# Normalising retention heads in two parts within the attention chunks, and a new tile order in the last chunk

## The chip, the cores and the metric

The kernel runs on the 8 cores of one Trainium2 chip, in one launch. The metric is the time of the slowest core in device microseconds. The cores exchange nothing: each has its own 128 prompt frames and 4 sample frames, and computes for itself whatever it needs of the other frames' keys, values and states. Matrix products run on TensorE (PE in the profile), whose results lie in eight banks of PSUM; VectorE (DVE), ScalarE (ACT) and GpSimd (POOL) do the rest, and SyncE (SP) issues all transfers, in order.

## The reference, cut to what matters

```python
h  = rms_norm(x, norm1);  z = h @ w_in            # 1024 -> 8 groups of 512, and a tail of 72
q_r, k_r = rope(...);     q_a, k_a = rope(...)    # 4 retention heads x 128, 8 attention heads x 64
o, s_new = retention_chunkwise(q_r, k_r, v_r, s0) # causal decay, carried state
# retention_output, for each of the 4 heads
mu  = mean(o);  var = mean((o - mu) ** 2)         # over the head's 128 columns
on  = (o - mu) * rsqrt(var + 1e-6) * gn_gain
y_r = silu(g_r) * on
y_a = sparse_attend(q_a, k_a, v_a, top 256 keys by the indexer's scores)   # softmax over them
x   = x + concat([y_r, y_a]) @ w_out              # 1024 x 1024
x   = x + relu(rms_norm(x, norm2) @ w_up) ** 2 @ w_down
y   = rms_norm(x, norm_final)
```

x has 1024 prompt frames and 32 sample frames. The outputs also hold the rotated keys, the values and the new retention states.

## The kernel before, in words

All engines walk through one list of items, `TL`, which `timeline()` writes out. Each engine handles the items that concern it, in the order of the list; semaphores connect them. `product(item)` appends a dense product and advances a clock by one. `later(n, item)` places an item once n more products have been appended. So one change of a number in a `later` moves work on all engines that take part in the item, SyncE's transfers among it.

The input projection is cut in chunks of 256 columns. The chunk `("A", p)` gives keys and values of one pair of attention heads, `("R", h)` keys and values of one retention head. Each is done for nine tiles of frames: seven of other cores (0 to 6), the core's own (`T_OWN`, 7) and the sample (`T_SMP`, 8). A full tile is 24 matmuls (L1253): weights and frames are split in a high and a low part, three passes over eight blocks. The sample tile needs one product of all its weights at the chunk's start (`sm`, L1300) and a short product of two matmuls for its rows (`picked_rows`, L1265). These products take three PSUM banks in turn (`TILE_USES`), freed when ScalarE has copied them into one of four tile buffers (`z_tiles`, L956). GpSimd rotates the keys (L778 to L780), ScalarE and VectorE write their high and low halves (`ahl`; VectorE's are L788 and L789), TensorE turns them (`kt`, L1405), and ScalarE copies the turned keys out. Cached keys of the sample (`cache`, four tiles) are loaded into the same tile buffers. A tile buffer is free when its low half is done and, for the own and the sample tile, when its keys and values have been written out.

In chunk A the tiles come in the order 0 to 6, own, sample. After a pair's chunk come the pair's attention steps, among the next dense products: three steps `qk` (scores, L1427; VectorE adds the mask, L1787; ScalarE's exponential, L1117), `tr` (probabilities turned, L1272, copied by ScalarE, their low half by VectorE, L1801), `pv` (times the values, L1458 and L1463; ScalarE's copy of half the sums and VectorE's sums, L1811 to L1815). For the last pair the dense products are the eight blocks of `part`: seven eighths of the output product for one block of 128 output columns each, 14 matmuls (L1524), which VectorE adds to x (L1883). The last eighth needs the last pair, and comes as `("O", 0..3)` (L1533). Then follow the up and down projections (L1244).

A retention head is finished by `rf1` (own keys turned; ScalarE copies them, L956, with two weighted copies), `rf2` (scores and state products, L1490 and L1492; VectorE, L1829 to L1837) and `rf3` (outputs, L1503 and L1504; VectorE copies them to `heads_out` and takes mean and variance, L1845 to L1849), one product apart. After all four heads, `("rn", 0)` takes the reciprocal of the variances on VectorE and its root on ScalarE (L1150), which needs a load of ScalarE's table; `("rn", 1)` subtracts the mean and scales, eight instructions on VectorE (L1865), and multiplies by the gate, two instructions (L1870). Then `("mix", 0)` turns the four heads on TensorE (L1272, eight turns), VectorE copies them with the gain to `x_mixed` (L1876) and ScalarE copies the three finished pairs beside them. All of `part` waits for that.

```python
elif kind == "mix":                               # VectorE, before
    dve.wait_ge(gain_in, 16)
    dve.wait_ge(mix_turned, 1)
    for cols, src in ((slice(0, P), ps[:, 0, :]), (slice(P, OWN), ps[:, 2, 0:4 * OWN_S])):
        ...
```

## Time and profile before

| | us |
|---|---|
| median of two runs (573.48 and 594.75) | 584.11 |
| the profiled execution | 571.34 |
| its span on the slowest core, 7 | 569.4 |
| TensorE busy in it | 510.0 (90%) |
| VectorE, ScalarE, GpSimd busy | 244.5, 220.2, 217.2 |

The span goes from the first to the last instruction of a core. The rows below are of core 7 where they don't name another. A row of the order in time shows the start, the length, the engine, the line and what the instruction writes and reads; "x14" means fourteen instructions in one piece, whose lengths overlap a little; in brackets stands how long the engine was idle before it and what ended that. PEclk is the granted clock of TensorE: 1.00 is 2.4 GHz, 0.50 is 1.2 GHz.

### The profile page before, as it was taken

The numbers are of one execution on the slowest core, as the hardware profiler recorded it, in microseconds if no ns is written. First come the engines' busy times: TensorE is split into PE (matmuls) and PEld (weight loads), VectorE is DVE, ScalarE is ACT, GpSimd is POOL, SyncE is SP. The second block draws the span as 40 slices with busy tenths as digits, with TensorE's granted clock in tenths as the row PEclk, the third lists the DMA queues.
The fourth block names the chain that finished last, engine by engine and source line by source line (L and its number), as shares of the span: only waits on it lengthen the run. The fifth ranks groups of instructions, "written<-read, shape, count | busy, mean of one in ns | idle before, by whom it ended". The sixth has DMA issues, their size and how long they took to land.

```text
span 569.4 us, 10287 instructions; the slowest of 8 cores (558.9 to 569.4 us)
## 1 busy us (share of the span) xinstructions
PE 510.0 (90%) x3905; PEld 463.2 (81%) x3905; DVE 244.5 (43%) x602; ACT 220.2 (39%) x528; POOL 217.2 (38%) x370
## 2 busy tenths in 40 slices
PE   3647989689999899999989999999799999999994
PEld 2334967579989699889858969989688999999993
DVE  1385477999999203423344343223535311100002
ACT  3537567443452515533665464324532211100002
POOL 0453154897887755636654545223300000000000
PEclk9977989887888878878899999999879999999998
DMA  8968301202120220221042120072098999985001
GB/s 249 306 191 252 111 6 72 75 1 78 36 87 2 75 75 0 75 79 34 26 150 74 43 96 2 1 230 59 12 314 315 289 306 355 374 294 195 1 1 39
DMA packets 20848, 70.88 MB, mean 124 GB/s; under 512 B 4240, under 2 KB 11288, under 8 KB 14144
## 3 DMA queue, kind: packets, MB, share of 16 engines
q1 hardware_dynamic: 20800, 70.22, 37.6%
q8 instruction: 32, 0.52, 0.4%
q14 instruction: 16, 0.13, 0.1%
HBM read 68.44 MB, written 1.76 MB: 123 GB/s over the span
## 4 chain that ended last, share of the span: by engine, by line
PE 75%; DVE 6%; ACT 5%; issue 5%; POOL 5%; DMA 4%; SPq 1%; ACTq 0%; POOLq 0%; DVEq 0%
PE psum L1253 34%; PE psum L1244 20%; PE psum L1272 3%; DMA idx_score<-in_xT_other 3%; PE psum L1324 2%; PE psum L1427 2%; PE psum L1524 2%; PE psum L1458 2%; POOL w_split L1204 2%; PE psum L1300 2%; PE psum L1405 1%; DVE x_split L1695 1%; PE psum L1393 1%; PE psum L1373 1%; DVE w_split L1701 1%
## 5 line engine op out<-in xcount | busy, mean ns | idle before, releaser
L1253 PE MATMUL psum<-w_split,x_split 128*128 128x256 f32 x1344 | 184.1, 299 | 0.0
L1253 PEld LDWEIGHTS psum<-w_split,x_split 128*128 128x128 f32 x1344 | 176.9, 209 | 1.3 <-ACT ret_own_kv L956 0.5
L956 ACT ACTIVATE z_tiles<-psum,rms 128x256 f32<-128x256 f32 (+1 forms) x64 | 30.2, 472 | 110.7 <-PE psum L1253 107.3
L1204 POOL TENSOR_TENSOR w_split<-w_raw,w_split 128x256 fp32r<-128x256 f32 x76 | 58.7, 805 | 32.4 <-ACT w_split L956 32.0
L778 POOL TENSOR_TENSOR rope_tmp<-z_tiles,sin 128x128 f32<-128x128 f32 (+1 forms) x64 | 31.3, 489 | 96.4 <-ACT z_tiles L956 95.2
L1244 PE MATMUL psum<-h,w_late 128*128 128x132 f32 x512 | 58.3, 277 | 0.0
L1244 PEld LDWEIGHTS psum<-h,w_late 128*128 128x128 f32 x512 | 58.2, 191 | 0.0
L1244 PE MATMUL psum<-u,w_late 128*128 128x132 f32 x512 | 57.8, 276 | 0.0
L1244 PEld LDWEIGHTS psum<-u,w_late 128*128 128x128 f32 x512 | 57.7, 190 | 0.0
L1253 PE MATMUL psum<-w_split,own_split 128*128 128x256 f32 x336 | 48.3, 306 | 7.9 <-DVE w_split L1701 5.3
L1253 PEld LDWEIGHTS psum<-w_split,own_split 128*128 128x128 f32 x336 | 45.7, 213 | 9.3 <-issue 9.3
L1590 DVE TENSOR_SCALAR_CACHE_REDUCE mask_bias<-idx_score,select_state 128x1024 bf16<-128x1024 f32 (+1 forms) x35 | 43.6, 1250 | 1.2
L780 POOL TENSOR_TENSOR z_tiles<-z_tiles,rope_tmp 128x128 f32<-128x128 f32 (+1 forms) x64 | 32.0, 499 | 5.0
L779 POOL TENSOR_TENSOR z_tiles<-z_tiles,cos 128x128 f32<-128x128 f32 (+1 forms) x64 | 31.4, 491 | 5.0
L788 DVE TENSOR_TENSOR att_k_split<-z_tiles,att_k_split 128x128 fp32r<-128x128 f32 (+1 forms) x39 | 14.1, 362 | 40.5 <-ACT att_v_split L956 40.4
L1670 DVE SCALAR_TENSOR_TENSOR u_relu<-psum,rstd_mid 128x264 f32<-128x264 f32 x16 | 6.9, 433 | 46.2 <-PE psum L1244 45.8
L1909 DVE TENSOR_TENSOR x<-psum,x 128x264 f32<-128x264 f32 x4 | 1.7, 433 | 55.9 <-PE psum L1244 55.9
L956 ACT ACTIVATE w_split<-w_raw 128x2048 fp32r<-128x2048 f32 (+1 forms) x14 | 25.4, 1812 | 0.0
L1175 ACT ACTIVATE x_sq<-psum 128x768 f32<-128x768 f32 (+3 forms) x4 | 2.4, 588 | 58.5 <-PE psum L1272 58.5
L960 ACT ACTIVATE u<-u_relu 128x264 f32<-128x264 f32 x16 | 6.8, 423 | 46.5 <-DVE u_relu L1670 46.5
L1787 DVE CUSTOM_DVE_ANT_0 att_probs<-psum,mask_bias 128x1024 f32<-128x1024 f32 (+1 forms) x12 | 12.6, 1050 | 28.0 <-PE psum L1427 28.0
L1801 DVE TENSOR_TENSOR att_pT<-psum,att_pT 128x512 fp32r<-128x512 f32 (+2 forms) x24 | 11.8, 505 | 22.8 <-ACT att_pT L956 22.8
(224 smaller groups left out, 749.2 us busy)
## 6 DMA issues: line engine op xcount, KB each, us to landing
w_late<-in_w_chunks SPq DMA_DIRECT2D x36, 1024.0 KB, 11.1
w_raw<-in_w_chunks SPq DMA_DIRECT2D x15, 1024.0 KB, 5.8
x_in_more<-in_xT_other SPq DMA_DIRECT2D x5, 512.0 KB, 10.3
heads_out<-in_x_other SPq DMA_DIRECT2D x4, 512.0 KB, 6.8
x_rows<-in_x_other SPq DMA_DIRECT2D x3, 512.0 KB, 6.6
w_raw_more<-in_w_chunks SPq DMA_DIRECT2D x1, 1024.0 KB, 14.3
idx_score<-in_xT_other SPq DMA_DIRECT2D x2, 512.0 KB, 11.7
z_tiles<-in_cache_k_att SPq DMA_DIRECT2D x16, 64.0 KB, 1.9
```

The lines of the kernel that those rows point to most:

```text
L778: chain(eng.tensor_tensor(b, exchanged(v), s, ALU.mult))
L779: chain(eng.tensor_tensor(flat_d, flat_x, tab(c, r, 2 * heads, half), ALU.mult))
L780: return eng.tensor_tensor(dst, dst, tmp, ALU.add)
L788: eng.tensor_tensor(ks[0:r, n % KS, :, 1, :].bitcast(F32R), z[:, 0, :, :], ks[0:r, n % KS, :, 0, :], ALU.subtract)
L956: return act.activation(out, in_, ACT.Copy, scale=scale)
L1204: ins = pool.tensor_tensor(lo, raw(c)[:, i, 0:w], hi.bitcast(F32), ALU.subtract)
L1244: ins = pe.matmul(banks[:, b, 0:OWN], w[:, k, b * P:(b + 1) * P], moving(k), start=first and k == 0, stop=last and k == KT - 1)
L1253: ins = pe.matmul(ps[0:r, bank, 0:w], tile_split(t, a, k), halves[:, b, k, 0:w], start=q == 0, stop=q == len(passes) - 1)
L1272: return pe.transpose(out, src, ident[0:r, 0:r])
L1590: return dve.tensor_scalar(view(bias, k), view(score, k), one(thr, k).bitcast(F32), float(KMAX - TOPK[k]), op, ALU.add, accum_out=one(cnt, k))
L1787: dve.tensor_tensor_reduce(pr[0:m, n % 2, 0:w], scores[0:m, 0:w], bias[0:m, BASE[k]:BASE[k] + w], 1.0, 3e38, ALU.add, ALU.min, low[0:m, n: ...
L1801: ins = dve.tensor_tensor(pT[0:kr, 1, j:j + nt, 0:LINES[k]], src, pT[0:kr, 0, j:j + nt, 0:LINES[k]].bitcast(F32), ALU.subtract)
```

## The change

The retention heads are finished earlier: heads 0 and 1 within attention chunk 1 and its surroundings, head 2 within chunk 2, head 3 within chunk 3. Heads 0 to 2 are normalised and gated within chunk 2, head 3 within chunk 3 (`NORMED`). Their turning, `("mix", 0)` and `("mix", 1)`, moves into chunk 3: three heads after its second tile, the last head after its last tile. The turned heads lie in the three banks of the products, and ScalarE instead of VectorE copies them to `x_mixed`, scaled by the gain, one head at a time. The tiles of chunk 3 come in the order 0, 1, sample, 2, 3, 4, own, 5, 6 (`LAST_ORDER`). The last pair's attention steps are due later: the first scores after the fourth block of `part`. VectorE's addition of a block to x becomes an item of its own, `px`, due 3.5 products later; block b from the fifth on waits for the addition of block b - 4, as before.

```diff
+LAST_ORDER = [0, 1, T_SMP, 2, 3, 4, T_OWN, 5, 6]
+NORMED = (range(0, RET_HEADS - 1), range(RET_HEADS - 1, RET_HEADS))
...
-        for n, (qk, tr, pv) in enumerate(((2, (4, 5), (5, 6)), (3, (6, 7), (7, 8)), (6, (8,), (9,)))):
+        steps = ((2, (4, 5), (5, 6)), (3, (6, 7), (7, 8)), (6, (8,), (9,)))
+        if p == PAIRS - 1:
+            steps = ((3.9, (5, 5.6), (5.5, 6.5)), (4.9, (6.6, 7.6), (7.5, 8.6)), (5.7, (8.7,), (8.8,)))
+        for n, (qk, tr, pv) in enumerate(steps):
...
     split_later(("Q", 6))
-    finish(0, 5)
+    finish(0, 2)
+    finish(1, 5)
...
-    finish(1, 8)
+    finish(2, 4)
+    later(6.2, ("rn", 0, 0))
+    later(7.2, ("rn", 0, 1))
     chunk("A", 2)
     split_later(("A", 3))
     attention(2)
     chunk("R", 3)
     later(1, ("load", CHUNK_NO[("O", 1)]))
     later(2.5, ("load", CHUNK_NO[("O", 3)]))
-    finish(2, 1)
-    finish(3, 4)
-    later(6.2, ("rn", 0))
-    later(7.2, ("rn", 1))
-    chunk("A", 3)
+    later(2.2, ("mix", 0))
+    finish(3, 3)
+    later(5.2, ("rn", 1, 0))
+    later(6.2, ("rn", 1, 1))
+    later(9.2, ("mix", 1))
+    chunk("A", 3, LAST_ORDER)
     attention(3)
     tl += [("x1",), ("load", FIRST_O + RAW - 1)]
-    product(("mix", 0))
     for b in range(KT):
+        later(3.5, ("px", b))
         product(("part", b))
     settle()
...
-TILE_USES = places("tail", "R", "A", "Q", "pt", "sm")
+TILE_USES = places("tail", "R", "A", "Q", "pt", "sm", "mix")
...
-                elif kind == "rn" and item[1] == 0:
-                    act.wait_ge(n_rec, 1)
-                    act.activation(rs[:, 2, 0, :], rs[:, 1, 0, :], ACT.Sqrt)
-                    act.activation(rs[0:OWN_S, 2, 1, :], rs[0:OWN_S, 1, 1, :], ACT.Sqrt).then_inc(n_rstd, 1)
+                elif kind == "rn" and item[2] == 0:
+                    part = head_cols(item[1])
+                    act.wait_ge(n_rec, item[1] + 1)
+                    act.activation(rs[:, 2, 0, part], rs[:, 1, 0, part], ACT.Sqrt)
+                    act.activation(rs[0:OWN_S, 2, 1, part], rs[0:OWN_S, 1, 1, part], ACT.Sqrt).then_inc(n_rstd, 1)
                 elif kind == "mix":
-                    act.wait_ge(mix_turned, 1)
-                    act.wait_ge(y_att, STEP[(PAIRS - 1, 0)])
-                    for k in range(2):
-                        ins = copy(xm[:, 4:7, QC[k]], pairs_out(k))
-                    ins.then_inc(mix_act, 1)
+                    act.wait_ge(mix_turned, item[1] + 1)
+                    act.wait_ge(gain_in, 16)
+                    for i, h in enumerate(NORMED[item[1]]):
+                        ins = copy(xm[:, h, :], ps[:, (TILE_USES[item] - 1) % 3, i * OWN:(i + 1) * OWN], gcol[:, h:h + 1])
+                    ins.then_inc(z_read, 1)
+                    if item[1] == 0:
+                        act.wait_ge(y_att, STEP[(PAIRS - 1, 0)])
+                        for k in range(2):
+                            ins = copy(xm[:, 4:7, QC[k]], pairs_out(k))
+                        ins.then_inc(mix_act, 1)
...
-                    pe.wait_ge(z_read, len(TILE_USES))
-                    pe.wait_ge(y_ret, 2)
-                    for f in range(4):
-                        turn(ps[:, 0, f * P:(f + 1) * P], y[:, 0, f * P:(f + 1) * P], P)
-                        ins = turn(ps[:, 2, f * OWN_S:(f + 1) * OWN_S], y[0:OWN_S, 1, f * P:(f + 1) * P], OWN_S)
+                    n = TILE_USES[item] - 1
+                    bank_ready(n)
+                    pe.wait_ge(y_ret, 2 * item[1] + 2)
+                    for i, f in enumerate(NORMED[item[1]]):
+                        turn(ps[:, n % 3, i * OWN:i * OWN + P], y[:, 0, f * P:(f + 1) * P], P)
+                        ins = turn(ps[:, n % 3, i * OWN + P:(i + 1) * OWN], y[0:OWN_S, 1, f * P:(f + 1) * P], OWN_S)
                     ins.then_inc(mix_turned, 1)
...
-                    pe.wait_ge(mix_dve, 1)
+                    pe.wait_ge(z_read, len(TILE_USES))
...
-                elif kind == "rn" and item[1] == 0:
+                elif kind == "rn" and item[2] == 0:
+                    heads = head_cols(item[1])
                     for k in range(2):
-                        ins = dve.tensor_scalar(rs[0:M[k], 0, k, :], mv[0:M[k], k, :, 1], EPS, None, ALU.add)
+                        ins = dve.tensor_scalar(rs[0:M[k], 0, k, heads], mv[0:M[k], k, heads, 1], EPS, None, ALU.add)
                     chain(ins)
                     for k in range(2):
-                        ins = dve.reciprocal(rs[0:M[k], 1, k, :], rs[0:M[k], 0, k, :])
+                        ins = dve.reciprocal(rs[0:M[k], 1, k, heads], rs[0:M[k], 0, k, heads])
                     ins.then_inc(n_rec, 1)
                 elif kind == "rn":
-                    dve.wait_ge(n_rstd, 1)
+                    dve.wait_ge(n_rstd, item[1] + 1)
                     for k in range(2):
                         m = M[k]
-                        for h in range(RET_HEADS):
+                        for h in NORMED[item[1]]:
                             part = y[0:m, k, h * P:(h + 1) * P]
                             ins = dve.tensor_scalar(part, part, mv[0:m, k, h, 0:1], rs[0:m, 2, k, h:h + 1], ALU.subtract, ALU.mult)
                     chain(ins)
                     dve.wait_ge(silu_done, 1)
+                    heads = head_cols(item[1])
                     for k in range(2):
-                        part = y[0:M[k], k, 0:GROUP]
-                        dve.tensor_tensor(part, part, gate[0:M[k], k, :], ALU.mult).then_inc(y_ret, 1)
-                elif kind == "mix":
-                    dve.wait_ge(gain_in, 16)
-                    dve.wait_ge(mix_turned, 1)
-                    for cols, src in ((slice(0, P), ps[:, 0, :]), (slice(P, OWN), ps[:, 2, 0:4 * OWN_S])):
-                        w = cols.stop - cols.start
-                        ins = dve.tensor_tensor(xm[:, 0:4, cols], src.rearrange("p (k c) -> p k c", k=4),
-                                                gcol[:, :].rearrange("p (k a) -> p k a", a=1).broadcast_to([P, 4, w]), ALU.mult)
-                    ins.then_inc(mix_dve, 1)
-                elif kind == "part":
+                        part = y[0:M[k], k, heads.start * P:heads.stop * P]
+                        dve.tensor_tensor(part, part, gate[0:M[k], k, heads.start * P:heads.stop * P], ALU.mult).then_inc(y_ret, 1)
+                elif kind == "px":
                     b = item[1]
-                    dve.wait_ge(product, PRODUCTS[item])
+                    dve.wait_ge(product, PRODUCTS[("part", b)])
                     dve.wait_ge(x1_in, 16)
                     dve.tensor_tensor(x1[:, b, :], ps[:, PART_BANKS[b % 4], 0:OWN], x1[:, b, :], ALU.add).then_inc(x1_part, 1)
                 elif kind == "O":
```

## Rows read from the trace of the kernel before

**Rows 1.** Spans and granted clock of the cores: the slowest.
```profile
core 7: 569.4 us, clock 0.901
```

**Rows 2.** Window: length, busy PE, PEld, DVE, ACT, POOL, then PEclk, DMA share, GB/s.
```profile
408.80:418.60 9.80, 8.68 (x36) 7.97 (x36) 2.89 (x8) 4.15 (x9) 0.45 (x1) 0.50 0.62 192
```

**Rows 3.** Order in time, TensorE, from chunk 3's end to the output product.
```profile
406.20 0.61 PE L1405 MATMUL psum<-ident_r,att_k_split 128*128 128x128 f32 x4 [2.18 <-ACT att_kT L956]
407.12 1.76 PE L1272 MATMUL psum<-consts,heads_out 128*128 128x128 f32 x8 [0.30 <-ACT z_tiles L956]
...
409.90 3.42 PE L1524 MATMUL psum<-x_mixed,w_late 128*128 128x132 f32 x14 [0.60 <-DVE x_mixed L1876]
...
414.06 2.05 PE L1427 MATMUL psum<-att_kT,att_qT 128*128 128x512 f32 x4 [0.52 <-issue]
415.90 3.15 PE L1524 MATMUL psum<-x_mixed,w_late 128*128 128x132 f32 x14
...
419.23 1.20 PE L1427 MATMUL psum<-att_kT,att_qT 128*128 128x512 f32 x4
420.26 1.74 PE L1524 MATMUL psum<-x_mixed,w_late 128*128 128x132 f32 x14
...
424.33 0.71 PE L1458 MATMUL psum<-att_pT,att_v_split 128*128 128x256 f32 x4 [0.31 <-DVE att_pT L1801]
424.88 0.60 PE L1272 MATMUL psum<-consts,att_probs 128*128 128x128 f32 x4
...
426.95 0.74 PE L1458 MATMUL psum<-att_pT,att_v_split 128*128 128x256 f32 x4
...
433.31 0.74 PE L1458 MATMUL psum<-att_pT,att_v_split 128*128 128x256 f32 x4
...
436.15 0.78 PE L1458 MATMUL psum<-att_pT,att_v_split 128*128 128x8 f32 x5
...
438.73 0.38 PE L1533 MATMUL psum<-x_mixed,w_late 128*128 128x132 f32 x1 [1.01 <-DVE x_mixed L1815]
```

**Rows 4.** Normalisation at chunk 3's end: groups, 396 to 410 us; table load in time.
```profile
L1865 DVE TENSOR_SCALAR heads_out<-heads_out,ret_mv,ret_rs 128x128 f32<-128x128 f32 (+1 forms) x8 | 2.9, 424 | 0.0
...
L1870 DVE TENSOR_TENSOR heads_out<-heads_out,gate 128x512 f32<-128x512 f32 (+1 forms) x2 | 1.3, 683 | 0.0
...
397.26 1.28 ACT L1150 ACT_TABLE_LOAD   x1
...
398.56 0.20 ACT L1150 ACTIVATE ret_rs<-ret_rs 128x4 f32<-128x4 f32 x1
```

**Rows 5.** Order in time, ScalarE: a head's finish; the own tile's copy.
```profile
385.05 0.30 ACT L956 ACTIVATE att_probs<-psum 128x160 f32<-128x160 f32 x1
385.24 0.68 ACT L956 ACTIVATE att_probs<-ret_own_kv,consts 128x128 f32<-128x128 f32 x2
...
405.31 0.47 ACT L956 ACTIVATE z_tiles<-psum,rms 128x256 f32<-128x256 f32 x1 [3.08 <-DVE att_v_split L789]
```

**Rows 6.** SyncE: the own keys' issue; landing of all cache loads (L901).
```profile
407.61 0.34 SPq L895 DMA_DIRECT2D out_k_att_prompt<-z_tiles  x1
...
DMA to landing us min/median/max: 1.8/2.0/3.2
```

**Rows 7.** VectorE: last instruction of a head's sums; the additions to x (line L1883).
```profile
429.01 0.28 DVE L1815 TENSOR_TENSOR x_mixed<-heads_out,psum 64x128 f32<-64x128 f32 x1
...
L1883 DVE TENSOR_TENSOR x<-psum,x x8: 285/295/296, 415.4 to 436.3; 128x132 f32<-128x132 f32 x8
```

**Rows 8.** Windows of core 0 about two short pauses of TensorE.
```profile
235.00:237.00 2.00, 1.07 (x7) 0.56 (x7) 1.37 (x2) 1.22 (x5) 2.00 (x3) 1.00 0.00 0
237.00:242.00 5.00, 4.80 (x47) 3.76 (x46) 1.92 (x10) 2.07 (x6) 1.32 (x2) 1.00 0.31 85
293.00:295.00 2.00, 0.68 (x6) 0.47 (x5) 0.69 (x1) 2.00 (x4) 0.00 (x0) 1.00 0.27 111
295.00:301.00 6.00, 6.00 (x40) 5.74 (x38) 2.47 (x7) 2.17 (x6) 4.61 (x6) 0.72 0.00 0
```

## What the change is predicted to do, and why

> **What bounds the kernel now.** I read the spans of the cores first [rows 1]. All eight cores do the same kind of work; the slowest in this execution is core 7 with 569.4 us. TensorE is busy for 510.0 us of the 569.4 (90%), in the order written out by hand, so a change pays only where TensorE stands still or runs at its lower clock. The execution took 571.34 us, 1.94 us more than the span. I make the sum against that. The median of the runs shown is 584.11 us, from two runs 21 us apart, 12.8 us (2.2%) above the profiled one; it says how widely executions lie, and no term is taken from it.
>
> Next the windows of granted clock, then TensorE alone in order of time, from the end of the last attention chunk to the rest of the output product. The place that the change is about is plain there. After the last 24-matmul tile TensorE waits 2.18 us for a copy of turned keys, then 0.30 us for the copy of the last tile, turns the four retention heads (1.76 us), and waits 0.60 us for VectorE's scaled copy [rows 3]. The granted clock falls behind this pause: from 408.8 to 418.6 it is 0.50, the lower level of 1.2 GHz [rows 2]. The first two blocks of the output product take 3.42 and 3.15 us there; the later ones take 1.74. The first score product takes 2.05 us, the second 1.20 [rows 3]. So the pause costs 3.1 us of standing and about 4.4 us of slow work (3.42 + 3.15 - 2 x 1.74 = 3.1, 2.05 - 1.20 = 0.85, an estimated 0.45 for the key turns beside them). With the 0.5 us before the first score product, that is 8.0 us, and it is all that the change can get.
>
> Why the pause is there: VectorE spends 2.9 us in eight subtract-and-scale instructions and 1.3 us in two gate products in one piece [rows 4]. The low halves of two key tiles queue behind it, ScalarE's copy of the own tile waits 3.08 us for a free buffer [rows 5], and the copies of turned keys queue behind that one.
>
> **The change, part by part.**
> Removed: the 8.0 us, if nothing takes their place. Each turn of a head now lies between dense products and costs the same time as before. The last piece of normalisation shrinks to one head of four, about a quarter of 2.9 + 1.3 us, so 1.1 us on VectorE, which four tile buffers cover.
>
> Head finishes move one stage forward, one more in chunk 1, one fewer in chunk 3. The work is equal. I cost it at nothing, since before they lie between 3.1 us products; if a cover is gone it is 0.5 us.
>
> Three heads normalised in chunk 2. The two steps stand there exactly where the old ones stood in chunk 3, after its sixth and seventh tile, with the same sixth and seventh tile's copies behind them. The block on VectorE is three quarters long: 0.75 x (2.9 + 1.3) = 3.15 us for 4.2. Old wait 2.18 us, less 1.0, leaves **1.2 us** of new waiting of TensorE at the end of chunk 2. The ends are 0 (the weight split behind it lets ScalarE catch up) and 2.2. Chunk 2 also gets one more table load of ScalarE, since the square root is now taken twice with an exponential between. It takes 1.28 us [rows 4]; the old step in chunk 3 had one too, so it is inside the 2.18 already. A longer hold of ScalarE there would lengthen the wait by as much.
> The load starts right behind the copy ahead of it and the square root starts right behind the load [rows 4]. The Trainium skill's page "ScalarE: Activation LUTs", section "What ACT_TABLE_LOAD costs", puts some 1.38 us of draining on top of a load of 1283 ns. The load's length agrees with the row and the draining does not show. By the page the new wait would be an estimated 2.6 us and the time an estimated 577 us. The sum goes by the row.
>
> The sample tile moves to third place in chunk 3. It is one short product (two matmuls), and the finish of head 3 counts products: its first step is now ahead of that short product and its second right behind. The second waits for ScalarE's copy and two weighted copies. Before, a 3.1 us tile lay between. ScalarE can begin on the heads 1.5 us after the tile, when TensorE has turned them; three head copies and the pairs' two take an estimated 1.3 us (from 0.3 for a copy of 160 columns, 0.47 for one of 256), and the finish copies 1.0 us [rows 5], so it is done at 3.8. TensorE has its turns and the short product, 2.5 us: **1.3 us** of waiting, ends 0 and 2.
>
> The own tile moves ahead of the last two. SyncE issues its keys and values only once rotated, 2.3 us after ScalarE's copy began [rows 5, 6], and the load of the last cache tile is now queued behind those two issues on the SyncE queue. It lands 2.0 us after its issue [rows 6], so some 5.6 us after the own product; ScalarE's in-order queue holds the last tiles' copies behind it (2.4 us of copies up to the last head's), TensorE reaches the output product at 8.0 us. I take **0.8 us**, ends 0 and 1.5. VectorE's copy of the heads is gone, ScalarE's has the same place at the end.
>
> The attention of the last pair is due later. This is the term that decides. Before, seven of the eight blocks lay between its steps and TensorE waited only 0.31 us there and 1.01 us at its end [rows 3]. Now four blocks stand ahead of its first score product, and four are left to fill a chain of three steps. Step by step:
> - First probabilities. From the second score product's end (420.4) to the first value product (424.33) VectorE and ScalarE need 3.9 us [rows 3]. TensorE has one turn group and one block for it, 2.2 us. Wait 1.7.
> - The eighth block now waits for the fourth addition, which VectorE does behind the head's sums. They end 2.3 us after the value product began (426.95 to 429.29), and the addition takes 0.3 [rows 3, 7]. TensorE has 1.1 us of work. Wait 1.5.
> - Second head, second half: from its turns to its value product 2.07 us (424.88 to 426.95), of which 0.45 is the turns [rows 3]. No block is left. Wait 1.6.
> - The sample step: 2.84 us from value product to value product (433.31 to 436.15) [rows 3], 1.1 us of work. Wait 1.7.
> - The rest of the output product needs all eight additions, and the last two now stand behind the last sums: 0.5.
> Together 7.0 us, less the 0.31 of now: **6.7 us**. Ends: 4 (if one wait hides another) and 8.
>
> Late weights start earlier, since the last tile no longer is the one whose rotation SyncE waits for. TensorE waits for no weights there before, so nothing.
>
> Sum: -8.0 + 1.2 + 1.3 + 0.8 + 6.7 = **+2.0 us** at full clock.
>
> The clock. Pauses of this size sometimes cost it. On core 0 TensorE was busy 0.68 us of 293 to 295 and the granted clock was 0.72 on average over the next 6 us; in 235 to 237 it was busy 1.07 us and the clock stayed at 1.00 [rows 8]. The four waits in the attention are of that order and close together. If the clock falls in their midst, two blocks (up to 1.7 us each) and the short products on the chain are stretched: up to 6 us. If it falls only behind the last of them, little work is left on the chain. I take 2 us. Sum **+4 us**: 571.3 + 4 = 575.5 us.
>
> **The rivals.**
> (a) The pause goes and the four blocks suffice, as the waits in the attention overlap with VectorE's and ScalarE's backlog less than I count. Then -8.0 + 1.2 + 1.3 + 0.8 + 1 = -3.7: 567.5 us. For it: the change puts a score product between blocks, and the first step does run beside block five and six. Against it: the 3.9 and 2.84 us of the chain are rows.
> (b) Slower by more: the clock falls twice more, at the end of chunk 2 and in the middle of the last attention. Two slow stretches replace one. It decides from a pause of some 1.3 us among short instructions on [rows 8]. Price: 2.0 + 3 (one stretch as in 295 to 301) + 6 = +11: 582 us.
> (c) The change doesn't do what it says: the last head's normalisation is still late, since ScalarE is held by the cache tile, and the pause before the output product stays 2 us with the fall of the clock. Then +2.0 + 1.2 + 4.4 = +7.6: 579 us. The 4.4 is the present slow work, which would come back.
>
> **How the numbers follow.** Forecast (+4, own range 0 to +7) 0.55; (a) 0.17; (b) 0.16; (c) 0.12. A measurement of this kernel can tell about 2% (11.4 us) from no change. No case is faster than that; half of (b) is slower by it. With some room for the spread of executions: faster 0.03, within 2% 0.86, slower 0.11. The range goes from (a), 567.5, less 2, to (b), 582, and on the upper side takes in part of the spread of executions, whose median lay 12.8 us above the profiled one: 565 to 590.
>
> **What would show it.** Right: TensorE goes from the last 24-matmul tile to the first block in about 2 us, with the clock at 1.00; the first four blocks take 1.74 each; between the first score product and the rest of the output product stand four waits of 1.5 to 1.7 us; a wait of about 1.2 us at the end of chunk 2 and one for ScalarE's copies behind the sample tile. Wrong: the attention runs without these waits (then (a)), or the 0.50 clock stays ahead of the first block (then (c)). I would be wrong altogether if another stage moved, above all the dense stages after the output product, where TensorE waits for nothing now.

## The result, and the profile after

The changed kernel takes **604.73 us** (median of 12 runs, 592.11 to 608.18); beside it, on the same chip, the kernel before took 590.33 us (10 runs, 571.49 to 605.0). The ratio is **1.0427** (95% interval 1.0268 to 1.0586): slower. The forecast was 575.5 us, within 2% of before.

In part of the executions of either kernel some pairs of cores (0 and 1, 2 and 3, and so on) run for a long stretch at a granted clock of 0.81, and a median holds such executions while a ratio leaves the worst of them out. The profiled execution (601.88 us) has such pairs. Spans and mean granted clock of five of its cores:

```profile
core 0: 564.7 us, clock 0.946
core 1: 571.8 us, clock 0.937
core 2: 599.9 us, clock 0.862
...
core 6: 592.1 us, clock 0.903
core 7: 588.0 us, clock 0.905
```

Cores 0 and 2 do the same work and lie 35 us apart. Core 0 shows what the schedule does, core 2 what sets the time.

**Core 0: the schedule.** TensorE's order in time, from the finish of head 3 to the output product; each row with a bracket is a wait. It answers to [rows 3].

```profile
377.99 0.61 PE L1509 MATMUL psum<-ret_qT,att_probs 128*128 128x128 f32 x4 [1.04 <-ACT att_probs L969]
...
399.65 0.42 PE L1291 MATMUL psum<-consts,heads_out 128*128 128x128 f32 x2
400.32 0.61 PE L1424 MATMUL psum<-ident_r,att_k_split 128*128 128x128 f32 x4 [0.24 <-ACT att_kT L969]
401.61 1.81 PE L1544 MATMUL psum<-x_mixed,w_late 128*128 128x132 f32 x14 [0.68 <-ACT x_mixed L969]
...
416.09 0.71 PE L1477 MATMUL psum<-att_pT,att_v_split 128*128 128x256 f32 x4 [1.58 <-DVE att_pT L1821]
...
422.36 1.81 PE L1544 MATMUL psum<-x_mixed,w_late 128*128 128x132 f32 x14 [1.41 <-DVE x L1897]
...
426.56 0.74 PE L1477 MATMUL psum<-att_pT,att_v_split 128*128 128x256 f32 x4 [1.48 <-DVE att_pT L1821]
...
429.39 1.29 PE L1477 MATMUL psum<-att_pT,att_v_split 128*128 128x8 f32 x5 [1.62 <-DVE att_pT L1821]
...
433.64 3.86 PE L1553 MATMUL psum<-x_mixed,w_late 128*128 128x132 f32 x16 [1.63 <-DVE x L1897]
```

The pause of 3.1 us ahead of the first block has shrunk to 0.24 + 0.68 us, and the block takes 1.81 us where it took 3.42. In its place stand one wait of 1.04 us and five of 1.4 to 1.6 us. Behind the last ones the clock is lower. Windows of this core (length, busy time and count of each engine, PEclk, DMA share, GB/s):

```profile
399.00:409.00 10.00, 9.07 (x77) 8.64 (x77) 2.39 (x9) 6.21 (x19) 3.01 (x6) 1.00 0.83 327
428.00:435.00 7.00, 3.98 (x17) 3.89 (x18) 2.31 (x13) 0.29 (x3) 0.00 (x0) 0.52 0.00 0
435.00:442.00 7.00, 7.00 (x49) 7.00 (x48) 3.29 (x9) 2.98 (x5) 0.00 (x0) 0.75 0.87 334
442.00:561.00 119.00, 115.18 (x1022) 114.30 (x1020) 12.13 (x29) 9.97 (x27) 0.00 (x0) 1.00 0.61 198
```

The stretch at 0.50 that [rows 2] shows ahead of the first block now lies at the very end of the attention and the start of the dense stages (rest of the output product, up and down projections). Core 0 needs 564.7 us, where the same core needed 560.2 before.

**Core 2: what sets the time.** The same stretches there:

```profile
441.00:452.00 11.00, 8.22 (x49) 8.13 (x50) 5.30 (x21) 3.14 (x6) 0.00 (x0) 0.69 0.33 109
452.00:596.20 144.20, 140.48 (x1036) 139.41 (x1034) 12.11 (x29) 10.01 (x28) 0.00 (x0) 0.81 0.51 174
```

From 452.0 us to the end of the dense stages the granted clock is 0.81, for 144.2 us. That window starts a little earlier in the work than the one of 119.0 us on core 0, so the two lengths can't be set against each other; the two projections alone can. In the page's costliest groups they take 138.7 us on core 2:

```profile
L1263 PE MATMUL psum<-u,w_late 128*128 128x132 f32 x512 | 69.5, 309 | 0.0
...
L1263 PE MATMUL psum<-h,w_late 128*128 128x132 f32 x512 | 69.2, 308 | 0.0
```

On core 0 the same groups take 116.4 us (57.8 + 58.6), and on the slowest core of the kernel before, where their line is L1244, 116.1 us:

```profile
L1244 PE MATMUL psum<-h,w_late 128*128 128x132 f32 x512 | 58.3, 277 | 0.0
...
L1244 PE MATMUL psum<-u,w_late 128*128 128x132 f32 x512 | 57.8, 276 | 0.0
```

The stretch at 0.81 costs core 2 some 22 to 23 us in the projections. The other 12 of its 35 us it had lost before them: its rest of the output product starts at 446.00 us, that of core 0 at 433.64. Before the change the window of the dense stages read

```profile
442.70:565.60 122.90, 118.86 (x1054) 117.97 (x1052) 12.55 (x31) 11.75 (x29) 0.00 (x0) 1.00 0.63 210
```

That core's mean clock of 0.901 [rows 1] came from elsewhere: from 121 to 281 us its clock is 0.79, on core 0 it is 0.95. So a long stretch near 0.81 exists before too, but there it lies in a stage where TensorE waits for others, and pairs that have it alone are 6 to 9 us later than the others. The changed kernel's core 2 has this one as well (0.79 from 119.5 to 281.1 us).

### The profile page after: what moved, and what is told of

Read it like the earlier page. It is cut to its first block, busy times and chain, and to the rows that moved or that the text cites. A ratio compares the mean times of both kernels' runs of the same rounds, so it can differ in the third digit from the quotient of the medians.

```text
span 599.9 us, 10301 instructions; the slowest of 8 cores (564.7 to 599.9 us)
## 1 busy us (share of the span) xinstructions
PE 531.6 (89%) x3905; PEld 484.7 (81%) x3905; DVE 241.8 (40%) x606; ACT 222.3 (37%) x535; POOL 221.1 (37%) x370
## 4 chain that ended last, share of the span: by engine, by line
PE 69%; POOL 9%; DVE 6%; ACT 6%; issue 5%; DMA 4%; SPq 1%; ACTq 0%; POOLq 0%; DVEq 0%
PE psum L1272 26%; PE psum L1263 23%; POOL w_split L1223 3%; PE psum L1291 3%; DMA idx_score<-in_xT_other 3%; PE psum L1343 2%; PE psum L1446 2%; PE psum L1544 2%; PE psum L1477 2%; PE psum L1319 1%; POOL z_tiles L793 1%; PE psum L1424 1%; POOL z_tiles L792 1%; POOL rope_tmp L791 1%; DVE x_split L1715 1%
## 5 line engine op out<-in xcount | busy, mean ns | idle before, releaser
L1272 PE MATMUL psum<-w_split,x_split 128*128 128x256 f32 x1344 | 186.3, 301 | 0.0
L1263 PE MATMUL psum<-u,w_late 128*128 128x132 f32 x512 | 69.5, 309 | 0.0
L1263 PEld LDWEIGHTS psum<-u,w_late 128*128 128x128 f32 x512 | 69.4, 223 | 0.0
L1263 PE MATMUL psum<-h,w_late 128*128 128x132 f32 x512 | 69.2, 308 | 0.0
L1263 PEld LDWEIGHTS psum<-h,w_late 128*128 128x128 f32 x512 | 69.0, 221 | 0.0
L792 POOL TENSOR_TENSOR z_tiles<-z_tiles,cos 128x128 f32<-128x128 f32 (+1 forms) x64 | 33.8, 528 | 5.0
L801 DVE TENSOR_TENSOR att_k_split<-z_tiles,att_k_split 128x128 fp32r<-128x128 f32 (+1 forms) x39 | 12.5, 321 | 36.1 <-ACT att_v_split L969 36.0
```

What stands on the lines that cost most here:

```text
L792: chain(eng.tensor_tensor(flat_d, flat_x, tab(c, r, 2 * heads, half), ALU.mult))
L801: eng.tensor_tensor(ks[0:r, n % KS, :, 1, :].bitcast(F32R), z[:, 0, :, :], ks[0:r, n % KS, :, 0, :], ALU.subtract)
L1263: ins = pe.matmul(banks[:, b, 0:OWN], w[:, k, b * P:(b + 1) * P], moving(k), start=first and k == 0, stop=last and k == KT - 1)
L1272: ins = pe.matmul(ps[0:r, bank, 0:w], tile_split(t, a, k), halves[:, b, k, 0:w], start=q == 0, stop=q == len(passes) - 1)
```

## The experiments

The expectations name theories. **A**: a fall of the clock to 0.50 close ahead of the dense stages, brought by TensorE's waits, makes pairs of cores run these at 0.81. **C**: it is something else in the change (the pause removed, the normalisation moved, more load). Others are named where they are used.

What I count is "late pairs": pairs of cores with a mean granted clock under 0.925 that are also 19 us or more slower than undisturbed pairs of the same kernel, which are those at 0.925 or more. Where the clock is under 0.88 the limit is 25 us, since two other stretches at 0.81, ahead of the dense stages, are taken to cost up to 21 us together. The rule was set after the runs, and only the profiled executions show in which stage a pair lost its time: for the others it is inferred from span and clock. The expectations of h1 and h2 still count by a rougher one, under which moment 4 had 9 of 28 for the kernel before, 3 of 16 for g1 and 7 of 24 for g4. The pairs of one execution are not independent. The runs fell into five moments, each with its own runs of the kernel before; moments 2, 3 and 5 are of one chip. The measurement of the result above comes ahead of them: of its pairs of the changed kernel 32 of 52 are late, and no spans of cores are on record for the 10 runs of the kernel before beside it.

| moment | before | runs with a longer fall of the clock ahead of the dense stages | runs with waits filled |
|---|---|---|---|
| 1 | 10 of 44 | e1 19 of 28, e2 22 of 28, e3 28 of 28 | e4 4 of 24 |
| 2 | 4 of 116 | e6 1 of 24 | e5 1 of 48, e7 0 of 48, e8 4 of 52 |
| 3 | 18 of 60 | f1 23 of 28, f4 21 of 28 | f2 14 of 32, f3 0 of 48 |
| 4 | 2 of 28 | g1 0 of 16 | g2 0 of 16, g3 1 of 16, g4 6 of 24 |
| 5 | 2 of 52 | h1 2 of 20 | h2 0 of 40 |

"Longer" is against the kernel before, whose clock is at 0.50 for 3.4 us ahead of the dense stages. In the profiles of the third column it is there for 6.8 or 10.2 us on every core but two: cores 2 and 5 of e2 have 3.4 us, and are late. In the fourth column all eight cores are at 1.00 for the last 15 us ahead of these stages in the profiles of e5, e7, f3, g2, g3 and h2; e4, e8 and f2 leave the last wait unfilled, and on part of their cores the clock still falls behind it. g4 is told below.

**The changed kernel again (e1, f1, g1, h1).** No edit.

> The changed kernel as it is, for comparison on one chip with the kernels beside it. On cores whose mean granted clock is about 0.94 the spans of the first profile were 565 to 572 us against 559 to 565 before, as the sum said; cores with a stretch at a granted 0.81 in the dense projections needed 588 to 600. Theory A (the waits in the last attention bring that stretch): nearly every execution again has cores with a mean clock under 0.91 and takes 592 to 608 us. Theory B (the stretch comes with the chip and the hour, not with the kernel): on another chip or hour its share is that of the kernel before, and the ratio falls to about 1.01.

> The changed kernel once more, beside the kernel before on whichever chip comes. The first two measurements were made where the kernel before itself showed the long 0.81 stretch in a quarter of the pairs of cores; on the chip of experiments five to eight it showed it in 4 of 116. If a calm chip comes: Theory A in its strong form (the waits of the last attention bring the stretch) expects it in most pairs, ratio 1.04 or more. The theory that the waits only raise the chance of it where the chip is near its limit expects it in few pairs and the schedule's own 4 to 5 us: ratio 1.007 to 1.012. If the restless chip comes: ratio 1.03 to 1.06 again.

> The changed kernel again, to see whether its cost belongs to the chip's condition at the time. Theory A (a fall of the clock to 0.50 of 6.8 to 10.2 us just ahead of the dense stages makes pairs of cores run these at 0.81, where the chip is restless): if the kernel before shows few such pairs beside it (under 10%), the change shows 10 to 30% and its ratio on its fastest runs is 1.010 to 1.015, the schedule's 6 us; if the kernel before shows 20% or more, the change shows 60 to 90% and a ratio of 1.04 to 1.06. Rival D (the change has it of its own, whatever the condition): 60% or more in either case.

> The changed kernel once more. On the last chip 3 of its 16 pairs of cores ran the dense stages at 0.81, beside 9 of 28 of the kernel before; on earlier ones 20 of 28 and 25 of 28, beside 11 of 44 and 18 of 60. Theory A (the fall to 0.50 ahead of the dense stages raises the share): its share is at least twice that of the kernel before beside it. Rival E (the share follows the chip and the moment alone, and the change only met bad ones): its share lies within a third of that of the kernel before. In both, its undisturbed executions take 576 to 580 us for the 565 to 568 of the kernel before.

Measured: e1 605.19 us, ratio 1.0635 (1.0523 to 1.0746); f1 603.91 us, 1.0538 (1.0513 to 1.0563); g1 588.6 us (4 runs, no ratio; before 581.85); h1 578.2 us, **1.0143** (1.0042 to 1.0244; before 568.27). The change has its loss of 5 to 6% in moments 1 and 3 and not in 4 and 5: rival D of g1's expectation (the loss is the change's own, whatever the condition) falls. At moments 4 and 5 its share of late pairs was no larger than that of the kernel before beyond chance, so theory A's "twice the share" is not borne out there; at moments 1 and 3 its share was 2.5 to 3 times that of before, and rival E (the share follows the chip and the moment alone) falls for these. Whether there are many late pairs goes with the moment; at such a moment the kernel decides how many.

h1 also gives what the change costs without late pairs: 572.7 to 579.1 us in four executions of five, for 566.3 to 567.3 in the undisturbed ones of before. That is 10 us, and core 0 above showed 4.5. Its spans show why:

```profile
core 2: 564.8 us, clock 0.946
...
core 6: 576.2 us, clock 0.932
```

Core 2 behaves as core 0 above. On core 6 the clock falls to 0.50 behind the 1.0 us wait of head 3's finish (mean 0.83 from 381 to 391 us), and again at chunk 3's end. TensorE's order there, first core 6, then core 2:

```profile
408.75 0.61 PE L1424 MATMUL psum<-ident_r,att_k_split 128*128 128x128 f32 x4 [2.08 <-ACT att_kT L969]
410.05 3.42 PE L1544 MATMUL psum<-x_mixed,w_late 128*128 128x132 f32 x14 [0.69 <-ACT x_mixed L969]
```

```profile
400.42 0.61 PE L1424 MATMUL psum<-ident_r,att_k_split 128*128 128x128 f32 x4 [0.70 <-ACT att_kT L969]
401.72 1.81 PE L1544 MATMUL psum<-x_mixed,w_late 128*128 128x132 f32 x14 [0.69 <-ACT x_mixed L969]
```

The old pause is back on core 6, with its 3.42 us block. SyncE's and ScalarE's rows show what it waits for, core 6 first: the last cache tile's load, and ScalarE's first instruction that waits for it.

```profile
403.63 0.43 SPq L914 DMA_DIRECT2D z_tiles<-in_cache_v_att  x1
...
407.47 0.31 ACT L969 ACTIVATE att_k_split<-z_tiles 128x128 fp32r<-128x128 f32 x1 [6.07 <-DMA z_tiles<-in_cache_v_att]
```

```profile
396.68 0.43 SPq L914 DMA_DIRECT2D z_tiles<-in_cache_v_att  x1
...
399.13 0.31 ACT L969 ACTIVATE att_k_split<-z_tiles 128x128 fp32r<-128x128 f32 x1 [4.69 <-DMA z_tiles<-in_cache_v_att]
```

From issue to use it takes 3.84 us on core 6 and 2.45 on core 2. Core 6 is late, and by then the cores ahead of it have begun their eight late weight loads of 1 MB each (core 2 at 399.86), if the cores start together: each one's times count from its own first instruction. Over all cores of three profiled executions (the first, g1 and h1) it is like this. The wait for the key copy is 0.2 to 1.2 us on 15 cores and 1.4 to 3.1 us on 8; one has no such row. All 8 issue their load between 399.9 and 405.5 us, when the first cores' weight loads have just begun (399.9 to 400.2 us), though not every load of that span is slow. Cores later still (core 2 of the profile above, at 409.65) see 2.1 us again. That the neighbours' loads are the cause is argued from these rows and not shown; no run took them away.

**e2: the old tile order and attention steps in the changed kernel.** The normalisation stays in two parts.

```diff
-        if p == PAIRS - 1:
-            steps = ((3.9, (5, 5.6), (5.5, 6.5)), (4.9, (6.6, 7.6), (7.5, 8.6)), (5.7, (8.7,), (8.8,)))
...
-    chunk("A", 3, LAST_ORDER)
+    chunk("A", 3)
...
-        later(3.5, ("px", b))
         product(("part", b))
+        tl.append(("px", b))
```

> The change without its new tile order and without the late attention steps and additions; the earlier finishes, the two-part normalisation and ScalarE's scaled copies stay. Sum from the traces: 8.0 us of pause and slow clock gone, 1.4 us of wait at the end of chunk 2 stays, the 1.0 behind the sample tile and most of the 6.1 in the attention go: about 6 us shorter than before on cores with an undisturbed clock, 553 to 559 us. Theory A: the dense stages run at 1.00 at least as often as before, ratio about 0.99. Theory C (the early normalisation or the removed pause brings the stretch, since the cores then enter the output product without a rest): the stretch at 0.81 is as frequent as in the whole change, ratio 1.03.

598.59 us (588.56 to 599.52), ratio 1.0495 (1.0413 to 1.0577). Undisturbed pairs are at 560.6 us, 8 below the change and level with before (the expected 553 to 559 missed), so the late steps and the new tile order together are what costs the undisturbed cores. The late pairs stay, 22 of 28. This spoke for C, but the kernel still waits 1.62 us up to 424.5 us on core 0, and the clock is at 0.50 from there for 6.8 us. f3 below settles it: nearly the same kernel with these waits filled.

**e3: the late attention steps alone in the kernel before.** The steps of the change, one product later for its place in the list, and `px`.

> The kernel before with one part of the change: the last pair's attention steps and the additions to x due later. The four waits of 1.4 to 1.6 us come, so 6 to 7 us more on cores with an undisturbed clock, 566 to 572 us. Theory A: nearly all executions have cores with the stretch at 0.81 in the dense projections, ratio 1.03 to 1.05. Theories B and C: the stretch is as frequent as before, ratio about 1.01.

604.67 us (603.58 to 623.78), ratio 1.0601 (1.0539 to 1.0662). All 28 pairs are late. Core 0:

```profile
438.20:448.40 10.20, 7.25 (x32) 7.16 (x33) 5.38 (x21) 1.76 (x6) 0.00 (x0) 0.50 0.17 59
451.00:595.20 144.20, 139.70 (x1030) 138.63 (x1029) 12.76 (x30) 10.11 (x27) 0.00 (x0) 0.81 0.53 175
```

The early normalisation isn't in this kernel and the old pause is: neither the one nor the lack of the other is needed for the loss.

**e4, f2, g2: the change with its waits filled.** Blocks 5, 6, 7 and 7 again are computed in the waits (the same results in the same places); g2 fills the last wait too, with two half passes whose results nobody reads.

```diff
+    for near, n in ((("tr", 3, 1, 0), 0), (("tr", 3, 1, 1), 1), (("tr", 3, 2, 0), 2)):
+        tl.insert(tl.index(near) + 1, ("fill", n))
...
+    tl.insert(tl.index(("O", 0)), ("rest_fill",))      # g2 alone
```

> The whole change, with four of the waits in the last attention filled: blocks 5 and 6 of the output product are done twice and block 7 three times, into the same banks, the last pass counting. A pass takes 1.6 us, about a wait. Results stay the same. The clock should stay at 1.00 until the last wait: 2 to 3 us less than the whole change on undisturbed cores. Theory A in its narrow form (the stretch at 0.81 follows the fall to 0.50 and the step up from it): the stretch becomes rarer, ratio 1.00 to 1.02. If the stretch comes with TensorE's load as such, it stays or grows, ratio 1.04.

> The fourth experiment once more (the whole change, four waits filled by repeated blocks). On a calm chip 1.003 to 1.010, since only the slow clock of the waits is taken away and the waits stay; on the restless chip the long 0.81 stretch again in few pairs of cores (4 of 24 in the fourth), against some 20 of 28 in the whole change beside it.

> The changed kernel with its four waits in the last attention filled by repeated blocks, and now the last wait ahead of the rest of the output product too, by two half passes. Left out: nothing; results of the repeats are not used or are the same. Theory A: no 0.50 stretch in the last 30 us ahead of the dense stages, hence few pairs at 0.81 there (0 to 10%), and 571 to 575 us, undisturbed pairs near 566. Theory C (the new order or the moved normalisation itself disturbs the clock of the dense stages): 30% or more of the pairs, 590 to 603 us.

e4 591.57 us with 4 of 24 late pairs, f2 602.59 us with 14 of 32. Against the unfilled change at the same moments, 19 of 28 and 23 of 28, filling goes with fewer; that f2 still had 14, where few were expected, shows that it doesn't switch them off. Both leave the last wait of 1.63 us unfilled, and behind it four cores of e4's profile and all eight of f2's still fall to 0.50, for 3.4 or 6.8 us. The fall doesn't sort the cores of one execution: in f2's profile the late pair (cores 2 and 3) has 3.4 us of it, and cores 4, 5 and 6, with 6.8 us, run their dense stages at 1.00. g2 576.89 us, ratio 1.0145 (1.0074 to 1.0216), no late pair in 16, undisturbed pairs at 567.2: filling gives no time where there are no late pairs, since the waits are the attention's chain. g1 had none either, so g2 tells nothing on C.

**e6, f4: the kernel before with nothing but a longer rest.** Its wait of 1.0 us ahead of the rest of the output product is drawn out to 5.8 us. VectorE writes zeros to a buffer that nothing reads before it is written again, and its last addition moves behind that.

```diff
+    tl.insert(tl.index(("O", 0)), ("rest",))
...
+                    if kind == "rest":
+                        for idle in range(8):
+                            dve.memset(u[:, 4 * idle:4 * idle + 4, :], 0.0)
```

> The kernel before with a longer rest of TensorE ahead of the dense stages: VectorE fills eight unused pieces of memory with zeros before it adds block 7, so that the rest of the output product waits some 3 to 4 us longer. Results stay the same. Theory A: the 0.50 stretch there grows from 3.4 to 7 or 10 us, most pairs of cores then show the long 0.81 stretch (11 of 44 in the kernel before), ratio 1.04 to 1.06; cores without it 565 to 568 us. Theory C: the stretch is no more frequent than before, ratio 1.01.

> The sixth experiment once more (the kernel before with the rest ahead of the dense stages drawn out from 1.0 to 5.8 us). On a calm chip ratio 1.013 again. On the restless chip Theory A expects the long 0.81 stretch in most pairs of cores, as in the whole change, ratio 1.04 or more; the theory that it is some other part of the change expects it in a quarter, as in the kernel before, ratio 1.01 to 1.02.

e6 574.08 us, ratio 1.0128 (1.0099 to 1.0157), 1 of 24: the 7 us by which undisturbed pairs are later. Theory A's "most pairs" missed at this moment. f4, the same kernel at moment 3, 602.88 us, ratio **1.0536** (1.0469 to 1.0603), 21 of 28. The change beside it had 1.0538 and 23 of 28. Cores 2 and 6 of f4, rest and dense stages of each:

```profile
440.20:450.40 10.20, 6.00 (x27) 6.04 (x28) 6.98 (x17) 2.89 (x5) 0.00 (x0) 0.50 0.33 108
452.00:593.80 141.80, 139.65 (x1031) 138.88 (x1029) 10.90 (x26) 9.19 (x23) 0.00 (x0) 0.81 0.53 173
```

```profile
435.60:445.80 10.20, 5.91 (x27) 5.94 (x28) 7.07 (x18) 2.79 (x5) 0.00 (x0) 0.50 0.28 96
445.80:568.00 122.20, 118.11 (x1047) 117.22 (x1046) 12.20 (x30) 10.28 (x28) 0.00 (x0) 1.00 0.59 207
```

The same rest, the same stretch at 0.50, and one core goes on at 0.81, the other at 1.00. A rest alone reproduces the whole loss of the change at that moment, and it is not enough by itself.

**e7, g3: the kernel before with its 1.0 us wait filled** by two half passes.

```diff
+                elif kind == "rest_fill":
+                    pe.wait_ge(x1_part, 5)
+                    block_product(7, 2, 4)
+                    block_product(7, 2, 4)
```

> The kernel before, with its last wait (1.0 us, ahead of the rest of the output product) filled by two half passes of four matmuls into a free bank. Results stay the same. Theory A: the 3.4 us stretch at 0.50 behind it goes or gets rarer, and with it the long 0.81 stretch, from 11 of 44 pairs of cores to 4 or fewer of 28; ratio 0.97 to 0.99. Theory C: no difference, ratio 1.00.

> The kernel before with its 1.0 us wait ahead of the rest of the output product filled by two half passes. Theory A: the pairs at 0.81 that the kernel before shows in a restless condition go to nearly none (0 to 5%), 566 to 572 us. If the pause ahead of the output product (kept here, 40 us earlier) counts as much, or the condition alone makes them: as many as the kernel before shows beside it.

e7 566.27 us, ratio 0.9993 (0.9975 to 1.0012), 0 of 48: no time in it, at a moment with few late pairs to lose (the expected 0.97 to 0.99 missed). g3 580.03 us, ratio 1.0203 (1.0148 to 1.0259), 1 of 16, but in the profile cores 0, 1, 4 and 5 are at 0.81 for 159 us from about 249 us on, ending ahead of the output product, at a cost of 15 us. That stretch starts ahead of anything the edit touches; the kernel before shows pairs of the same clock and delay at moments 4 and 5. The expected 566 to 572 us missed.

**e5, e8: e2 with its waits filled** (block 7 again behind the first turns of the last step; e5 also two half passes).

```diff
+    tl.insert(tl.index(("tr", 3, 2, 0)) + 1, ("fill",))
+    tl.insert(tl.index(("O", 0)), ("rest_fill",))      # e5 alone
```

> The second experiment (tile order and attention steps of before, the rest of the change kept) with its two last waits of the attention filled: block 7 of the output product is done once more after the sample step's turns, and two half passes of four matmuls into a free bank stand before the rest of the output product. Results stay the same. Theory A (the clock's fall to 0.50 just ahead of the dense stages, and the step up from it, bring the 0.81 in them): the 0.50 stretch at 425 to 431 goes, and of the pairs of cores under a quarter show the long 0.81 stretch, against 22 of 28 in the second experiment; cores without it 554 to 558 us; ratio to before 0.97 to 0.99. Theory C (more load in the stages before brings the stretch): three quarters of the pairs show it as before, ratio 1.02 or more.

> As the fifth, but only block 7 is done once more; the wait of 1.0 us ahead of the rest of the output product stays. Theory A: like the kernel before in its last 10 us, so a 0.50 stretch of 3.4 us and the long 0.81 stretch in about a quarter of the pairs of cores, between the second and the fifth experiment; ratio 0.99 to 1.00; cores without it 556 to 559 us.

e5 568.22 us, ratio 1.0026 (1.0005 to 1.0047); e8 567.55 us, 1.0009 (0.9992 to 1.0025). The normalisation in two parts costs nothing with the old steps, and gains nothing: undisturbed pairs at 561.0 and 560.1 us for 561.2. Moment 2 had few late pairs anyway, so these two tell nothing on theories A and C.

**f3, g4, h2: a better version.** e5, with the additions of blocks 0 to 5 due 2.5 products later, so that VectorE doesn't stand in them when it is needed for the scores: in e5 the second score product waited 3.17 us for it on core 0.

```diff
+        if b < 6:
+            later(2.5, ("px", b))
         product(("part", b))
+        if b >= 6:
+            tl.append(("px", b))
```

> The fifth experiment with one mend: on core 0 there the second score product waited 3.2 us for VectorE, which stood in the addition to x whose transfer had not landed. Here the additions of blocks 0 to 5 are due 2.5 products later. All cores should then be as short as the undisturbed ones of the fifth, 555 to 559 us; ratio to before on a calm chip 0.985 to 0.995, on the restless chip 0.96 to 0.99 if Theory A holds.

> The best version so far once more: old tile order and attention steps, blocks 0 to 5 due earlier, block 7 again behind the first turns of the last attention, and two half passes ahead of the rest of the output product. Theory A: 0 to 3% of pairs at 0.81 in the dense stages, 566 to 572 us, ratio 0.993 to 0.998 on fastest runs. If its 0 of 48 was luck: as many as the kernel before.

> The filled version of the old order, whose share was 0 of 48 beside 18 of 60, and then 7 of 24 beside 9 of 28. Theory A: under half the share of the kernel before. Rival E: the same share. In both, undisturbed executions take 563 to 567 us.

f3 570.14 us beside 592.27 of before, ratio 0.9953 (0.9929 to 0.9977; 0.96 to 0.99 was expected), no late pair in 48 at the moment where before had 18 of 60 and the change 23 of 28. It didn't escape the moment: 32 of its 48 pairs are under 0.925, and in its profile core 2 is at 0.80 from 119.1 to 281.3 us. But from 380 us to the end of the dense stages all eight cores are at 1.00. f3 has the early normalisation and no pause, so C falls for this moment. h2 563.98 us beside 568.27, ratio **0.9942** (0.9924 to 0.9961). Undisturbed pairs of f3, g4 and h2 are at 558 to 559 us, 2 to 4 us below those of the kernel before beside them. That is what is left of the 8 us of the pause. Core 0 of h2, from chunk 3 to the end of the dense stages:

```profile
380.00:554.00 174.00, 170.72 (x1468) 165.97 (x1466) 34.54 (x111) 34.61 (x97) 10.56 (x22) 1.00 0.62 212
```

g4 was 599.18 us beside 581.85, with 6 of 24 late pairs, and its profile contradicts A in its strict form. Core 6 of it:

```profile
380.00:409.50 29.50, 28.52 (x227) 26.24 (x227) 10.83 (x45) 16.88 (x58) 11.77 (x24) 1.00 0.24 83
409.50:567.70 158.20, 158.20 (x1158) 156.45 (x1157) 23.32 (x63) 17.44 (x39) 0.00 (x0) 0.81 0.64 220
```

Here 0.81 begins amid dense work, with no 0.50 ahead, 25 us ahead of the dense stages. The expected 0 to 3% missed. The version wins at two moments of three, by half a per cent where few late pairs are in play; at the third it lost.

## Why the prediction was wrong

**Where it held.** On cores that keep their clock (core 0 of the profile, core 2 of h1) the schedule came out term by term: chunk 2's end 1.39 us for 1.2 (and 0.5 more of issue ahead of the first scores there); behind the sample tile 1.04 for 1.3; the cache tile and the last copy 0.92 for 0.8; the attention's waits 1.58, 1.41, 1.48, 1.62 for 1.7, 1.5, 1.6, 1.7, and 1.63 ahead of the rest for 1.5, together 6.4 more than before for 6.7. With -8.0 that is +2.2 for +2.0. With the clock at 0.50 once at the end, core 0 is 4.5 us later than before, for +4. Rival (a) falls: the waits don't hide one another. The load of ScalarE's table costs no more than its row: on core 6 of h1 it starts at 393.94 and takes 1.28 us, and the square root starts at 395.23. The draining by which the Trainium skill's page "ScalarE: Activation LUTs", section "What ACT_TABLE_LOAD costs", gave 577 us doesn't show here either.

**The step that failed is "The clock".** It priced the four waits by the short products that a clock of 0.50 would stretch, 0 to 6 us, and took 2. What came of the change on the cores that set the time was 22 to 23 us in the dense stages and some 6 us ahead of them. It also took from [rows 8] that the clock falls from a pause of some 1.3 us on; the kernel before itself has 0.50 from 439.3 to 442.7 us on core 7, behind its wait of 1.01 us [rows 3]. Two things lie outside the step.

First, on part of the cores the clock fell behind *other* new waits: behind the 1.04 us of head 3's finish, and behind the cache tile's load, whose term of 0.8 (ends 0 and 1.5) became 2.77 us there (2.08 and 0.69). From head 3's finish to the first block core 6 of h1 loses 2.9 us to core 2, and as much again from there to the rest of the output product. It was 5.5 us behind before that; cores of the kernel before lie as far apart without any long stretch at 0.81 (558.9 to 565.2 us). The metric is the slowest core, so these cores make 10 us out of 4.5. That lies between rivals (c) (+7.6) and (b) (+11). On these cores (c) has its sign in the trace, the 0.50 clock ahead of the first block, though not by its cause, since the last head's normalisation isn't late; the falls of (b) stand at other places than it said. I gave (c) 0.12 and (b) 0.16. At a moment such as the fifth the time would have been about h1's 578 us, inside the range.

Second, the stretch at 0.81 in the dense stages, 22 to 23 us on a core. The prediction named these stages as what would make it altogether wrong, and gave that no chance in the sum. The clue stood in [rows 1]: a mean clock of 0.901 on the slowest core, which the one stretch of [rows 2] cannot make. I took the windows around the change and didn't ask where the rest of the lost clock lay; a window over 121 to 281 us would have shown 0.79, and the question what happens if that stretch falls into the dense stages would have followed.

The kernel before has late pairs as well, in 27% of its pairs at moments 1 and 3. With the longer fall ahead of the dense stages it is 113 of 140 (81%) there, and with the waits filled, in whole or in part, 18 of 104 (17%). At the other moments it is 8 of 196, 3 of 60 and 12 of 244 for the three columns.

**What stays open.** What puts the chip into the condition of moments 1 and 3; whether late pairs need the fall itself or only a dense start after less load; why e4 and f2, one kernel, had 4 of 24 and 14 of 32; why cores whose clock falls for 3.4 us can be late and cores with 6.8 or 10.2 us not; and the stretches of g3 and g4, which no rest precedes. That a rest of TensorE just ahead of the dense stages, with the fall behind it, raises the share at such moments is shown by f4, and f3 shows the share gone without them; why it does so is not shown.

## What to carry to other kernels

Ask of every wait that a change adds what TensorE does next: a wait of 1.5 us in the midst of short products costs itself, one just ahead of the longest dense stage can make it more likely that this stage runs at a lower clock. Price a change for the slowest core, at the phase in which it arrives, not for the core whose trace is cleanest. And account for a core's mean granted clock completely before predicting: a stretch at a lower clock in a stage that waits anyway is cheap where it is and dear where it may go.

## What the runs showed of the hardware

Beside 1.00 and 0.50 there is a granted clock of 0.81. It came on the two cores of a pair within 0.3 us, each counted from its own first instruction (452.0 and 451.7 us on cores 2 and 3, 444.5 and 444.3 on 6 and 7 of the change). In g4 three such stretches lasted 158.6, 157.9 and 158.2 us, whether they began at 249, 420 or 409 us. The two projections take 1.2 times as long in it (138.7 for 116.4 us).

The Trainium skill's page "TensorE: Matmul & The Clock Gate", section "Seeing it yourself", tells of a limiter that takes a whole die down to 81.2% once a third core of it runs dense matmuls, and holds it while the load lasts. The level agrees. The reach doesn't: in f4's profile cores 4 and 5 are at 0.81 from 455 to 560 us, and cores 6 and 7, of the same die and in the same stage, at 1.00. Nor does the condition: in the profile of before all eight cores are at 1.00 from 445 to 550 us, in the dense stages.
